# Second leg of a two-layer trunk: 64 dots ahead of the mixers' gate, value-row sums from the picks on

**Profiler page.** How to read it: one execution, slowest core, us unless ns; L and a number is a source line. 1 busy time by engine, 2 the same in 40 slices (tenths; PEclk the granted TensorE clock), 3 DMA queues, 4 the chain that set the end, 5 groups by cost and what they waited for, 6 DMA issues and landing times.

```text
span 3686.5 us, 30271 instructions
## 1 busy us (share of the span) xinstructions
PE 1842.4 (50%) x10176; PEld 896.1 (24%) x10176; DVE 2257.0 (61%) x5758; ACT 251.4 (7%) x683; POOL 2339.6 (63%) x2067
## 2 busy tenths in 40 slices
PE   6835362646546563556636455364636464233333
PEld 4325130412223230232314122131304122000000
DVE  5357847675667748655476756776485856645420
ACT  1200100001000100001000010000000010000000
POOL 0005667676677767466666776767676766776763
PEclk9667575767767775777767676676857676555655
DMA  6427898999999999999999999999999989999996
GB/s 238 194 108 288 285 396 317 384 352 363 396 324 378 369 404 340 405 404 416 375 378 354 346 374 409 330 385 355 373 366 380 352 335 414 331 376 370 374 340 241
DMA packets 314669, 1282.61 MB, mean 348 GB/s; under 512 B 34954, under 2 KB 35210, under 8 KB 303506
## 3 DMA queue, kind: packets, MB, share of 16 engines
q0 software_dynamic: 294912, 1073.87, 77.4%
q1 hardware_dynamic: 18740, 201.83, 13.5%
q10 hardware_dynamic: 864, 4.99, 0.3%
HBM read 1272.16 MB, written 8.39 MB: 347 GB/s over the span
## 4 chain that ended last, share of the span: by engine, by line
POOL 34%; PE 16%; DMA 16%; DVE 16%; issue 13%; another core or an unknown queue 4%; ACT 1%; SPq 0%; POOLq 0%; DVEq 0%; ACTq 0%
POOL ringV L232 19%; POOL ringU L222 15%; DMA ringV<-in_peer_v,idxP 9%; PE py L467 6%; DVE ringU L781 5%; DMA ringU<-in_peer_u,idx_g 4%; PE pj L539 3%; PE pj L610 2%; DMA ringU<-in_peer_u,idx_w 1%; PE pj L706 1%; PE pw L507 1%; DMA wring<-in_w_mod 1%; PE pj L482 1%; PE pw L680 1%
## 5 line engine op out<-in xcount | busy, mean ns | idle before, releaser
L781 DVE CUSTOM_DVE_ANT_0 ringU<-ringU,h2g 128x1024 f32<-128x1024 f32 x1024 | 1223.0, 1223 | 814.8 <-DMA ringU<-in_peer_u,idx_g 578.7
L232 POOL DMA_INDIRECT ringV<-in_peer_v,idxP x1024 | 1162.5, 1135 | 563.9 <-issue 280.7
L467 PE MATMUL py<-ringV,wm 128*32 128x512 f32 x4096 | 825.6, 922 | 1169.7 <-DMA ringV<-in_peer_v,idxP 993.1
L222 POOL DMA_INDIRECT ringU<-in_peer_u,idx_g x960 | 1106.7, 1153 | 464.6 <-issue 281.7
L467 PEld LDWEIGHTS py<-ringV,wm 128*32 128x32 f32 x4096 | 161.5, 145 | 1696.4 <-issue 1619.3
L539 PE MATMUL pj<-hT,wring 128*128 128x128 f32 (+1 forms) x2560 | 320.0, 288 | 17.9 <-issue 8.4
L539 PEld LDWEIGHTS pj<-hT,wring 128*128 128x128 f32 (+1 forms) x2560 | 308.8, 197 | 51.2 <-issue 37.6
L222 POOL DMA_INDIRECT ringU<-in_peer_u,idx_w x64 | 65.5, 1024 | 291.0 <-DVE gate_w L1262 265.6
L706 PE MATMUL pj<-wring,mixT 128*128 128x512 f32 x256 | 118.3, 622 | 9.7 <-ACT mixT L314 9.7
L680 PE MATMUL pw<-hT,ckv_all 128*128 128x128 f32 x320 | 76.3, 390 | 73.0 <-issue 43.8
L482 PE MATMUL pj<-ident,wk 128*128 128x128 f32 x168 | 44.4, 370 | 132.1 <-DVE wk L1143 70.5
(11 more groups left out here) (293 smaller groups left out, 1943.1 us busy)
## 6 DMA issues: line engine op xcount, KB each, us to landing
wring<-in_w_in SPq DMA_DIRECT2D x28, 2048.0 KB
wring<-in_w_mod SPq DMA_DIRECT2D x24, 2048.0 KB
wring<-in_w_out SPq DMA_DIRECT2D x16, 2048.0 KB
wring<-in_peer_w_q SPq DMA_DIRECT2D x16, 2048.0 KB
ringV<-in_peer_v,idxP POOLq DMA_INDIRECT x1024
ringU<-in_peer_u,idx_g POOLq DMA_INDIRECT x960
wring<-in_w_in SPq DMA_DIRECT2D x8, 784.0 KB
x_mix<-xs SPq DMA_DIRECT2D x8, 512.0 KB
```

The lines of the kernel that those rows point to most:

```text
L222: pool.indirect_dma_start(out=ringU[k % NR][:, :], out_offset=None, in_=ux, in_offset=bass.IndirectOffsetOnAxis(ap=idx[:, k:k + 1], axis=0 ...
L232: pool.indirect_dma_start(out=ringV[r % NR][:, :], out_offset=None, in_=vx, in_offset=bass.IndirectOffsetOnAxis(ap=idx[:, at:at + 1], axis=0),
L467: mm = t.matmul(py[32 * j:32 * j + 32, c * 512:(c + 1) * 512], wm[e % 2][:, at:at + 32], ringV[(4 * m + j) % NR][:, c * 512:(c + 1) * 512] ...
L781: v.tensor_tensor_reduce(out=ringU[k % NR][:, :], in0=ringU[k % NR][:, :], in1=h2g[:, :], scale=1.0, scalar=0.0, op0=ALU.mult, op1=ALU.add ...
```

**Starting point.**

- time, median of 3: 3676.49 us (3669.6 to 3686.75)
- the profiled execution: its time, its span: 3688.39 us, 3686.5 us
- VectorE busy: 2257.0 us (61%)
- GpSimd busy: 2339.6 us (63%)
- TensorE matmuls busy: 1842.4 us (50%)
- mean DMA rate over the span: 348 GB/s
- gathers of rows, share of 16 DMA engines: 77.4%

**Task.**

```python
def block_fn(args):                       # 128 tokens; e, g: 128 experts and gates per token
    hx, e, g = args
    act = jax.nn.gelu(jnp.einsum('tkd,td->tk', peer_u[e], hx))
    return jnp.einsum('tk,tkd->td', g * act, peer_v[e])
...
x = x + g1 * (mix @ w_out[l])             # mixers' output, gated, added
h = rms_norm(x, norm2_g[l]) * (1.0 + sc2) + sh2
x = x + g2 * peer_ffn(h, ...)             # routing, then block_fn
```

**Modification.** Leg 1 gets tables of its own, chosen by the leg's number g. Dot 64 stands at the stage "states", before the gate of the spatial group; the GELU and the turning of the first half's weights move from heads 4 to 6 to the stretch between "states" and the picks. The sums over value rows (`mix`, in steps of four rows, 16 to 32 in this leg) start at "picked".

```diff
+DOTS_SECOND = {"start": 8, "projected": [0, 28, 36, 46], "states": 64, "gated": 72, "scored": 76,
+               "picked": [76 + (r + 1) * 10 // 16 for r in range(16)], "heads": [86 + (h + 1) * 16 // 8 for h in range(8)],
+               "values": 104, "x1": 105, "queries": 113, "routing": [116, 118, 120, 122, 124, 126, 127]}
+MIX_SECOND = {"start": 16, "projected": [16] * 4, "states": 16, "gated": 16, "picked": 19,
+              "heads": [19, 20, 20, 21, 21, 22, 22, 23], "values": 24, "x1": 25, "h2": 25, "queries": [26, 27], "routing": 30}
...
-def dots_by(b, stage, i=None):
-    n = (DOTS_FIRST if is_first(b) else DOTS)[stage]
+def dots_by(g, stage, i=None):
+    n = (DOTS_SECOND if g == 1 else DOTS_FIRST if g % NB == 0 else DOTS)[stage]
...
# ScalarE
                     columns(mix_by(g, "states"))
+                    if g == 1:
+                        squashed(0)
...
+                    if g == 1:
+                        turned(0, pw[:, 1536:1664])
...
-                        if u is not None and h == turnover(b) + 2:
+                        if g > 1 and h == turnover(b) + 2:
                             turned(0, pw[:, 1536:1664])
...
# TensorE, behind the GLU's matmuls
+                    if g == 1:
+                        t.wait_ge(S["bu_used"], 1)
+                        weights_turned(pw[:, 1536:1664], 0)
+                        t.wait_ge(S["wT_sb"], 1)
...
# VectorE
                     gathered(dots_by(g, "states"))
+                    if g == 1:
+                        activate(0)
                     v.wait_ge(S["g_ps"], 1)
...
                     v.tensor_scalar(y, y, 0.5, None, ALU.mult).then_inc(S["yg_ready"], 1)
+                    if g == 1:
+                        weigh(0)
                     gathered(dots_by(g, "gated"))
```

More of the change, by code:

```diff
@@ L81, in seen, with mix_by @@
     return (b + 1) * T
-def dots_by(b, stage, i=None):
-    n = (DOTS_FIRST if is_first(b) else DOTS)[stage]
+def dots_by(g, stage, i=None):
+    n = (DOTS_SECOND if g == 1 else DOTS_FIRST if g % NB == 0 else DOTS)[stage]
     return n if i is None else n[i]
-def mix_by(b, stage, i=None):
-    n = (MIX_FIRST if is_first(b) else MIX)[stage]
+def mix_by(g, stage, i=None):
+    n = (MIX_SECOND if g == 1 else MIX_FIRST if g % NB == 0 else MIX)[stage]
     return n if i is None else n[i]
@@ L324, in modulation @@
                             copy(modb[:, n * 512:(n + 1) * 512], pw[:, 1024 + (n % 2) * 512:1536 + (n % 2) * 512], "mod_sb")
-                            columns(mix_by(b, "mod", n))
+                            columns(mix_by(g, "mod", n))
                 if mixers:
@@ L334, in leg @@
                     a.activation(pr[:, 512:1536], xs[:, :], ACT.Square, accum_out=col(SS1)).then_inc(S["ss1"], 1)
-                    columns(mix_by(b, "start"))
+                    columns(mix_by(g, "start"))
                     for n in range(2):
@@ L343, in leg @@
                         if n < 3:
-                            columns(mix_by(b, "projected", n))
+                            columns(mix_by(g, "projected", n))
                     copy(kiT_all[:, bass.ds(b * T, T)], pj[1][:, 128:256], "ki_cached")
@@ L350, in leg @@
                                     allow_slow_non_contiguous=True).then_inc(S["gain2_in"], 16)
-                    columns(mix_by(b, "states"))
+                    columns(mix_by(g, "states"))
+                    if g == 1:
+                        squashed(0)
                     a.wait_ge(S["ckvT_ps"], 1)
@@ L360, in leg @@
                     a.activation(wk[:, 256:512], wk[:, 256:512], ACT.Tanh, scale=GELU_S).then_inc(S["glu_th"], 1)
-                    columns(mix_by(b, "gated"))
+                    columns(mix_by(g, "gated"))
                     a.wait_ge(S["z_ps"], 1)
@@ L378, in leg @@
                                          scale=AHD ** -0.5 / SLOPES[2 * i + n]).then_inc(S["qa_sb"], 1)
-                    columns(mix_by(b, "picked"))
+                    columns(mix_by(g, "picked"))
                     def evac_p(h):
@@ L400, in leg @@
                             evac_p(h - 1)
-                        if u is not None and h == turnover(b) + 2:
+                        if g > 1 and h == turnover(b) + 2:
                             turned(0, pw[:, 1536:1664])
-                        columns(mix_by(b, "heads", h))
-                        if u is not None and h == turnover(b):
+                        columns(mix_by(g, "heads", h))
+                        if g > 1 and h == turnover(b):
                             squashed(0)
@@ L408, in leg @@
                     copy(mixT[:, 512:1024], pw[:, 1536:2048], "yc_sb")
-                    columns(mix_by(b, "values"))
+                    columns(mix_by(g, "values"))
                     a.wait_ge(S["x1_ready"], 2)
-                    columns(mix_by(b, "x1"))
+                    columns(mix_by(g, "x1"))
                     a.activation(hT[:, :], xs[:, :], ACT.Square, accum_out=col(SS2)).then_inc(S["ss2"], 1)
-                    columns(mix_by(b, "h2"))
+                    columns(mix_by(g, "h2"))
                     for n in range(2):
@@ L416, in leg @@
                         copy(hT[:, n * 512:(n + 1) * 512], pj[n][:, :], "h2T_sb")
-                    columns(mix_by(b, "queries", 0))
+                    columns(mix_by(g, "queries", 0))
                     for n in range(2):
@@ L421, in leg @@
                         if n == 0:
-                            columns(mix_by(b, "queries", 1))
+                            columns(mix_by(g, "queries", 1))
                     for _ in range(2):
-                        columns(mix_by(b, "routing"))
+                        columns(mix_by(g, "routing"))
                     a.wait_ge(S["top_ready"], 1)
@@ L518, in modulation @@
                                  start=False, stop=True).then_inc(S["mod_ps"], 1)
-                        mix(mix_by(b, "mod", n))
+                        mix(mix_by(g, "mod", n))
                 if u is not None:
@@ L528, in leg @@
                             modulation(m)
-                    mix(mix_by(b, "start"))
+                    mix(mix_by(g, "start"))
                     t.wait_ge(S["h_ready"], 1)
@@ L553, in leg @@
                     mm.then_inc(S["proj_ps"], 1)
-                    mix(mix_by(b, "projected", 0))
+                    mix(mix_by(g, "projected", 0))
                     wt = weights()
@@ L574, in leg @@
                         t.wait_ge(S["proj_sb"], 1)
-                    mix(mix_by(b, "projected", 1))
+                    mix(mix_by(g, "projected", 1))
                     wt = weights()
@@ L580, in leg @@
                     across(pj[0][:, 384:512], wt, 512, 384, 128).then_inc(S["proj_ps"], 1)
-                    mix(mix_by(b, "projected", 2))
+                    mix(mix_by(g, "projected", 2))
                     wt = weights()
@@ L588, in leg @@
                     along(pj[1][:, 256:260], wt, gc, 192, 4).then_inc(S["proj_ps"], 1)
-                    mix(mix_by(b, "projected", 3))
+                    mix(mix_by(g, "projected", 3))
                     if is_first(b):
@@ L613, in leg @@
                         modulation(6)
-                    mix(mix_by(b, "states"))
+                    mix(mix_by(g, "states"))
                     t.wait_ge(S["vn_ready"], 1)
@@ L628, in leg @@
                         modulation(8)
-                    mix(mix_by(b, "gated"))
+                    mix(mix_by(g, "gated"))
                     t.wait_ge(S["yg_ready"], 1)
@@ L656, in leg @@
                         mm.then_inc(S["qa_ps"], 1)
-                    mix(mix_by(b, "picked"))
+                    mix(mix_by(g, "picked"))
                     if b > 0:
@@ L688, in leg @@
                             values(h - 1)
-                        if u is not None and h == turnover(b) + 2:
+                        if g > 1 and h == turnover(b) + 2:
                             weights_turned(pw[:, 1536:1664], 0)
-                        mix(mix_by(b, "heads", h))
+                        mix(mix_by(g, "heads", h))
                     values(AH - 1)
@@ L699, in leg @@
                     mm.then_inc(S["yc_ps"], 1)
-                    mix(mix_by(b, "values"))
+                    mix(mix_by(g, "values"))
                     t.wait_ge(S["yc_sb"], 1)
@@ L708, in leg @@
                         mm.then_inc(S["out_ps"], 1)
-                    mix(mix_by(b, "x1"))
+                    mix(mix_by(g, "x1"))
                     t.wait_ge(S["h2_ready"], 1)
@@ L713, in leg @@
                              "h2T_ps" if k % 4 == 3 else None)
-                    mix(mix_by(b, "h2"))
+                    mix(mix_by(g, "h2"))
                     t.wait_ge(S["h2T_sb"], 2)
@@ L721, in leg @@
                         mm.then_inc(S["pq_ps"], 1)
-                        mix(mix_by(b, "queries", n))
+                        mix(mix_by(g, "queries", n))
                     t.wait_ge(S["pq_sb"], 2)
@@ L728, in leg @@
```

(64 more changed lines are left out.)

**Predicted.** The prediction saw the second leg waiting on row transfers, its DMA unused early and its queues full later. About 20 us less waiting against 6 us for the dots gave -14 us: 3662 us, range 3638 to 3686.

**Outcome.** Change in run time: +1.6%.

| | before | after |
|---|---|---|
| median | 3668.25 us (10 runs, 3644.97 to 3688.09) | 3724.56 us (10 runs, 3701.25 to 3740.04) |
| ratio, with 95% interval | | 1.0156 [1.0118, 1.0194] |
| profiled execution: time, span | 3688.39 us, 3686.5 us | 3729.65 us, 3727.8 us |
| VectorE busy | 2257.0 us | 2257.7 us |
| GpSimd busy | 2339.6 us | 2324.9 us |

A forecast was written before the change was run, and what follows sets the result against it.

The forecast's parts named there:

- gate and picks come 39 to 51 us later: Second leg, before the gate: 34 more dots at 1.14 to 1.5 us each delay gate and picks by 39 to 51 us.
- two ends of a range: Early dots before the gate: 1.14 us each back to back, or 1.5 us each at the pace gathers feed them.
- The pace of 1.5 us: Early dots of the second leg: gathers feed only about 13 in 20 us, 1.5 us each.
- 39 us come back from heads and routing: Second leg's heads and routing: without the 34 dots, the VectorE gets 39 us back.
- the value rows, started some 20 us earlier, take off about 20 us of waits: Second leg: value rows spread over picks, heads and queries, taking off most of two transfer waits, about 20 us.
- the transfers at 445 and 536 us: Second leg before the change, queues full: the chain waits on row transfers, 7.1 us at 445 and 13.4 us at 536.
- The other side that was named: Second leg: gate slips 51 us, 39 + 10 return, value sums stall picks; leg ends 15 to 20 us later, 3695 us.
- later legs are untouched: Legs after the second: the change leaves them as they were; only the second leg, 369 us, changes.

**Why the prediction was wrong.**

The main cause of the measured outcome is a lock-step of the VectorE, TensorE and GpSimd in the attention heads of the second leg. GpSimd issues down rows and value rows from one queue in turn, four and four. With the new tables the value row in front waits for a value sum that TensorE does in the same pair of heads in which the VectorE asks for the down row behind it. Four times the VectorE stood idle for 17 us, with the DMA engines at 0.45 of their time. With nothing changed but the order of that queue, value rows behind the next down rows, the leg fell from 431.5 to 374.5 us and the kernel from 3724.56 to 3677.25 us, against 3666 to 3668 us before. With the value sums one step earlier instead it took 3685.61 us. The ratio to the kernel before went from 1.0156 to 1.0044 and 1.0063: by these medians the lock-step is 60 to 72% of the loss.

The Trainium skill, in "PSUM — Partial Sum Buffer", section "Engine vs sequencer instructions", says that GpSimd's queue is strictly first in, first out. The trace agrees: a down row whose buffer was free left the queue at 485.06 us, behind four value rows, the first of which waited 13.4 us. The Trainium skill, in "Perfetto Trace Analysis", section "Optimization Strategy", reads a gap that repeats evenly as a possible sign of too few buffers. The trace agrees in part: the gaps of 17 us repeat, and the value row waited for a buffer of eight to come free. But four rows of lead in the tables, or another order of issue, closed them with the same eight.

Point by point:

- That gate and picks come 39 to 51 us later, by the cost of 34 early dots: too small. The gate's product came 54 us later in the leg, the first pick 66 us and the first head 71 us (133.1 to 204.3 us). By the first head 38 more dots stand, 46.5 us of busy VectorE (56.5 to 103.1 us), and the dots waited 30.0 us for down rows. Before the change they waited there for the leg's first row alone, 5.7 us, and that wait is the same after (5.8 us). I had taken the cost of the dots and the pace of the rows as two ends of a range; here they added up. The pace of 1.5 us was misread, too: 13 gathers in 20 us lie between 12 early in the leg, all of them down rows, and 14 late in it, half of them value rows. 12 down rows in 20 us are 1.7 us each, and 34 of those 57 us. One wait of 9.7 us for TensorE no longer shows.
- That 39 us come back from heads and routing: right outside the heads. Output projection and routing gave back 10 and 29 us, 39 us in all. With the lock-step taken out by earlier sums the heads gave back 17 us more.
- That the value rows, started some 20 us earlier, take off about 20 us of waits: this step failed and decided the outcome. The start was as early as foretold: the first sum came 154 us into the leg instead of 177 us. But the sums that followed stood in the heads one to a pair, about 23 us apart, and the waits of the dots for down rows in the heads rose from 24.4 to 69.5 us. I read the transfers at 445 and 536 us as a bandwidth that one spreads, and did not follow what each gather stands behind in the queue. In the four runs with the lock-step broken these waits are 20.8 to 24.3 us, about what they were before: the earlier start takes off 4 us at most there.
- The other side that was named, 15 to 20 us more if "the value sums then also stall the picks", had the right pair, sums and gathers, but in the picks, where 5 us were lost, and not in the heads, where 31 us were.
- That later legs are untouched: not quite. The second leg hands less work over, so that the third leg's first dot follows the second leg's last routing step after 6.8 us, where it took 17.0 us before.

With the sums one step earlier, the way to the first head is 68 us longer than before, the heads 17 us shorter, the rest 39 us shorter, together 12 us longer (368.0 to 380.4 us). Of these 12 us, 10 come back at the leg's end. Counted up to the third leg's first dot, the second leg is 2 us longer than before with the sums one step earlier, 3 us with two steps, 13 us with the dots of the heads two heads later, and 4 us shorter with GpSimd's order alone changed. So by three of these four traces the early dots cost ahead of the heads about what they return behind. By time, these kernels are 0.4 to 0.6% slower than the one before, 16 to 23 us. One execution of each was traced, and executions of one kernel differ by 24 to 43 us, so where these 16 to 23 us lie stays open. No run separated the dots' own cost from the waits for their rows.

**What to carry to other kernels.**

When two streams share one issuing queue, count for each entry what it waits for and which consumer stands behind it. Here a table of "so many by this stage" lacked the lead for one round of sum, issue and landing, 17 us, and one step of four rows was enough. When a trace puts a wait down to a transfer, look at the DMA engines meanwhile: here a wait of 17 us held a transfer of 6 us, and the engines stood at 0.45 of their time; the rest was the queue. And work moved ahead of a stage can cost its waits for data on top of its busy time, as the early dots did, with 30.0 us of waits beside 46.5 us of work.

**What the runs showed of the hardware.**

With the DMA engines at 0.45 of their time and the VectorE idle, gathers of 128 rows each left GpSimd 1.25 us apart (0.94 us each and 0.30 us between), and a down row landed 6.25 us after its issue began. Over the kernel before, the same instruction lasted 1.13 to 1.15 us on the mean, and up to 2.55 us. How long an issue lasts does not go with how full the transfers are: the 11 issues that began at 280 to 300 us lasted 1.50 us on the mean, with a DMA share of 0.90, and the 13 at 580 to 600 us 0.98 us, with 1.03. It goes with the VectorE. During the first 0.94 us of 640 of the kernel's 2048 issues the VectorE was idle, and none of these lasted longer than 0.95 us; the other 1408 lasted 1.23 us on the mean. The run with GpSimd's order changed shows both kinds: the first of these issues fell beside a dot at 473.02 us, the second into a pause of the VectorE.

```profile
473.09 1.97 POOL L239 DMA_INDIRECT ringV<-in_peer_v,idxP  x1 [1.33 <-PE py L479]
...
481.27 0.94 POOL L229 DMA_INDIRECT ringU<-in_peer_u,idx_g  x1 [0.30 <-issue]
```

No run changed the one to see the other follow, so that the VectorE lengthens the issue is read from traces alone.
